# First value weights fetched before the last small loads, and the output stage joined to the block before it, in an 8-core hybrid attention layer

**Profiler page.** One profiled execution on the slowest core, in us unless ns is written; L12 is line 12 of the kernel. 1 busy time (PEld: TensorE's weight loads), 2 busy tenths in 40 slices (PEclk: granted clock), 3 DMA queues, 4 the chain that ended last, 5 costly groups with the idle time before them and its releaser, 6 DMA issues. The chain is left out here.

```text
span 382.1 us, 7049 instructions; the slowest of 8 cores (379.4 to 382.1 us)
## 1 busy us (share of the span) xinstructions
PE 357.2 (93%) x2828; PEld 348.2 (91%) x2828; DVE 279.5 (73%) x486; ACT 217.5 (57%) x387; POOL 32.4 (8%) x56
## 2 busy tenths in 40 slices
PE   2999999997899999999999999999999999968992
PEld 2999999987899999999999999999999999967881
DVE  3678988866978668677677767967866788376846
ACT  4477798745655454454545546555697787356401
POOL 8600000036300000000000000000100000000002
PEclk9999999999999999999999999999999999989997
DMA  7987850023030030301102030323438699500002
GB/s 213 297 257 245 265 174 3 0 81 153 2 110 3 3 110 2 111 0 38 74 3 111 1 111 2 115 106 111 124 120 307 230 300 306 158 0 2 0 0 110
DMA packets 6961, 41.61 MB, mean 109 GB/s; under 512 B 897, under 2 KB 1170, under 8 KB 2578
## 3 DMA queue, kind: packets, MB, share of 16 engines
q1 hardware_dynamic: 6498, 40.13, 32.0%
q10 hardware_dynamic: 432, 1.05, 0.7%
HBM read 40.13 MB, written 1.05 MB: 108 GB/s over the span
## 5 line engine op out<-in xcount | busy, mean ns | idle before, releaser
L850 ACT ACTIVATE beta<-zs 128x512 f32<-128x512 f32 x32 | 19.2, 601 | 57.8 <-PE zs L1144 55.2
L1008 DVE TENSOR_TENSOR wT_lo<-tb,wT_hi 128x512 fp32r<-128x512 f32 x32 | 22.1, 691 | 32.8 <-ACT wT_hi L879 32.4
L998 DVE TENSOR_TENSOR_SCAN prod<-keep,carry 128x256 f32<-128x256 f32 x56 | 38.9, 736 | 0.0
L879 ACT ACTIVATE wT_hi<-tb 128x512 fp32r<-128x512 f32 x32 | 19.2, 600 | 29.9 <-PE tb L1154 29.7
L1128 PE MATMUL k_ps<-wvka_hi,x_hi 128*128 128x272 f32 x112 | 33.4, 298 | 0.3 <-PEq L91 0.3
L1548 PE MATMUL mt<-kd_hi,x_hi 128*128 128x256 f32 x112 | 31.9, 285 | 0.6 <-DVE kd_lo L1427 0.6
L1128 PE MATMUL k_ps<-wvka_lo,x_hi 128*128 128x272 f32 x112 | 32.4, 289 | 0.0
L1128 PE MATMUL k_ps<-wvka_hi,x_lo 128*128 128x272 f32 x112 | 32.3, 288 | 0.0
L1128 PE MATMUL kt_ps<-x_hi,wk_hi 128*128 128x256 f32 x112 | 32.1, 287 | 0.0
L1128 PE MATMUL v_ps<-wvka_hi,x_hi 128*128 128x256 f32 x112 | 32.0, 286 | 0.0
L1128 PE MATMUL kt_ps<-x_lo,wk_hi 128*128 128x256 f32 x112 | 31.8, 284 | 0.0
(11 more groups left out here) (351 smaller groups left out, 1241.5 us busy)
## 6 DMA issues: line engine op xcount, KB each, us to landing
x_raw<-in_xT SPq DMA_DIRECT2D x7, 1024.0 KB, 4.9
x_raw<-in_x_pre SPq DMA_DIRECT2D x7, 1024.0 KB, 6.9
x_raw<-in_w_gate SPq DMA_DIRECT2D x4, 1024.0 KB, 4.8
wo_raw<-in_w_out SPq DMA_DIRECT2D x4, 1024.0 KB, 9.1
x_raw<-in_w_vka SPq DMA_DIRECT2D x2, 1056.0 KB, 7.3
x_raw<-in_x_gk SPq DMA_DIRECT2D x4, 512.0 KB, 6.3
x_raw<-in_w_own SPq DMA_DIRECT2D x2, 1024.0 KB, 6.5
third_raw<-in_w_own SPq DMA_DIRECT2D x2, 512.0 KB, 10.9
```

What stands on the lines that cost most here:

```text
L850: nc.scalar.activation(beta[:, s], z, ACT.Sigmoid, scale=SCALE)
L879: nc.scalar.activation(wT[0][:, n % 2], tb[:, :].rearrange("p (i t q) -> p i t q", i=2, t=TILES), ACT.Copy).then_inc(wt_rounded, 1)
L998: last = nc.vector.tensor_tensor_scan(prod[:, s, t, 0:OWN][:, ::-1], k, k, 1.0 if j == 0 else before[:, t, :], ALU.mult, ALU.bypass)
L1008: nc.vector.tensor_tensor(wT[1][:, n % 2], tb[:, :].rearrange("p (i t q) -> p i t q", i=2, t=TILES), wT[0][:, n % 2].bitcast(F32), ALU.sub ...
```

**Old kernel.**

| what | value |
| --- | --- |
| time, median of 3 runs (lowest to highest) | 383.67 us (383.64 to 385.42) |
| profiled execution: its time, span of its slowest core (core 7) | 383.85 us, 382.1 us |
| spans of the cores 0 to 7 | 380.7, 380.0, 379.4, 379.9, 381.1, 380.8, 380.0, 382.1 us |
| mean granted clock of the cores 0 to 7 | 0.997, 0.996, 0.995, 0.996, 0.989, 0.993, 0.996, 0.989 |
| busy on core 7: PE, DVE, ACT | 357.2, 279.5, 217.5 us (93%, 73%, 57%) |
| granted PE clock from 338.4 to 345.9 us: cores 0 to 3, 5 and 6; core 4; core 7 | 1.00; 0.79; 0.77 |
| chain that ended last, from 347.36 us on | PE without a break to 374.62 us, then DVE to 379.6 us |

**Computes.**

```python
def _layer(x, mem, w_in, w_a2, b_a, gla_nw, w_mkv, w_out, ln_g, ln_b):
    proj = x @ w_in
    ...
    # GLA: S_t = diag(a_t) S_{t-1} + k_t^T v_t,  o_t = q_t S_t
    o_gla = _gla(...)
    o_gla = o_gla * lax.rsqrt(jnp.mean(jnp.square(o_gla), axis=-1, keepdims=True) + RMS_EPS) * gla_nw
    ...
    mix = jnp.concatenate([o_gla * jax.nn.silu(gg), o_sb * jax.nn.silu(sg), o_mem * jax.nn.silu(mg)], axis=-1)
    y = mix @ w_out
    return _layer_norm(ALPHA * x + y, ln_g, ln_b)
```

**Modification.** The load of the first value weights (`wv_raw`) moves ahead of the last group of `loads` (`nw`, `ln_w`, `ln_c`); its wait and its destination stay. `finish_own` no longer opens a `Block`: its instructions go into the block that `stick_prefix` and `gla_prefix` share, which closes after it. The semaphores of `gla_prefix` live as long, and the orderings that the meeting of the engines gave are now single waits.

```diff
             for p in range(1, NPRE):
 ...
                 sp.dma_start(x_raw[p % 2], ins["x_pre"][p]).then_inc(x_loaded[p % 2], 16)
+                if p == NPRE - 1:
+                    sp.wait_ge(kd_done, K_READ + 1)
+                    sp.dma_start(wv_raw, ins["w_gv"][0]).then_inc(wv_loaded, 16)
                 if p == 1:
                     sp.wait_ge(stick["gate_ready"], len(GATE_COLS))
                     sp.wait_ge(stick["av_done"], UNITS)
                 with nc.allow_non_contiguous_dma(reason="128 weights, once"):
                     for place, src in loads[p - 1:p] if p < NPRE - 1 else loads[p - 1:]:
                         sp.dma_start(place, src).then_inc(later_loaded, 16)
-            sp.wait_ge(kd_done, K_READ + 1)
-            sp.dma_start(wv_raw, ins["w_gv"][0]).then_inc(wv_loaded, 16)
 ...
-                                            ALU.subtract)
+                                            ALU.subtract).then_inc(ahead_split, 1)
 ...
+        return dict(s_ready=s_ready, s_done=s_done, w_split=w_split, ahead_split=ahead_split, gate_taken=stick["gate_taken"])
 ...
 def finish_own(...):
-        block = ctx.enter_context(nc.Block())
 ...
+            act.wait_ge(prefix["s_ready"], 1)
             round_w(EARLY, 6)
 ...
+            dve.wait_ge(prefix["gate_taken"], len(GATE_COLS))
             update_state()
 ...
             def attend(s):
-                if s:
-                    pe.wait_ge(st_done, 1)
+                pe.wait_ge(*((st_done, 1) if s else (prefix["s_done"], 2)))
 ...
             add_to_state()
+            pe.wait_ge(prefix["ahead_split"], 1)
+            pe.wait_ge(prefix["w_split"], EARLY + 1)
             for n, k in enumerate(AHEAD):
 ...
-        gla_prefix(...)
-        merged.close()
-        middle.close()
-        finish_own(...)
+        prefix = gla_prefix(...)
+        middle.close()
+        finish_own(..., block, prefix)
+        merged.close()
```

More of the change, by code:

```diff
@@ L1228, in stick_prefix, with gla_prefix @@
                     low_done=low_done, low_copied=low_copied, near_loaded=load_done(NPRE + NG + 1), units=NUNIT)
-def gla_prefix(nc, ins, x_hi, x_lo, x_words, wk, k_all, ga_all, ident, later, w2, low_0, low_t, low_words, k_ps, gate, gv, mem_out, o_sb, w_raw, w_early, late, loads, block, stick):
+def gla_prefix(nc, ins, x_hi, x_lo, x_words, wk, k_all, ga_all, ident, later, w2, low_0, low_t, low_words, k_ps, gate, gv, mem_out, o_sb, w_raw, w_early, late, loads, block, sems, stick):
     with ExitStack() as ctx:
@@ L1241, in gla_prefix @@
         ps = lambda n, s: ctx.enter_context(nc.psum_tensor(n, s, F32))
-        sem = lambda n: ctx.enter_context(nc.semaphore(n))
+        sem = lambda n: sems.enter_context(nc.semaphore(n))
         X_AT = lambda p: (NPRE + len(GATE_COLS) + 1 + p) % 2
@@ L1281, in gla_prefix @@
         v1_ready, v1_taken = sem("v1_ready"), sem("v1_taken")
-        mem_turned, ahead_gated, ahead_rounded = (sem(n) for n in ("mem_turned", "ahead_gated", "ahead_rounded"))
+        mem_turned, ahead_gated, ahead_rounded, ahead_split = (sem(n) for n in (
+            "mem_turned", "ahead_gated", "ahead_rounded", "ahead_split"))
         mem_ps = logit[1][:, :].rearrange("p (a t) -> p a t", t=P)
@@ L1639, in subtract_references, with finish_own @@
                                    ALU.subtract)
-def finish_own(nc, ident, gate, gv, qs, att, kd, end_decay, o_sb, k_all, x_hi, x_lo, wk, w_raw, w_early, late, x_own, nw, ln_w, ln_c, out):
+def finish_own(nc, ident, gate, gv, qs, att, kd, end_decay, o_sb, k_all, x_hi, x_lo, wk, w_raw, w_early, late, x_own, nw, ln_w, ln_c, out, block, prefix):
     AHEAD = range(GLA_H, KC)
@@ L1952, in hybrid_layer @@
                  (ln_w[:, :], ins["ln_g"][0].partition_broadcast(P)), (ln_c[:, :], ins["ln_b"][0].partition_broadcast(P))]
-        gla_prefix(nc, ins, x_hi, x_lo, x_raw, wk, k_all, ga_all, ident, later, w2_parts, low_0, low_t, low_words, k_ps, gate, gv, mem_out, o_sb, w_raw, w_early, late, loads, block, stick)
+        prefix = gla_prefix(nc, ins, x_hi, x_lo, x_raw, wk, k_all, ga_all, ident, later, w2_parts, low_0, low_t, low_words, k_ps, gate, gv, mem_out, o_sb, w_raw, w_early, late, loads, block, sems, stick)
+        middle.close()
+        finish_own(nc, ident, gate, gv, qs, att, kd, end_decay, o_sb, k_all, x_hi, x_lo, wk, w_raw, w_early, late, x_own, nw, ln_w, ln_c, out, block, prefix)
         merged.close()
-        middle.close()
-        finish_own(nc, ident, gate, gv, qs, att, kd, end_decay, o_sb, k_all, x_hi, x_lo, wk, w_raw, w_early, late, x_own, nw, ln_w, ln_c, out)
 def build_program(nc):
```

**Predicted.** PE was taken to bound the kernel, with both idle times on the path; core 0's span of 380.7 - 1.53 - 1.53 = 377.6 us plus 1.75 us gave 379.4 us, range 378.0 to 381.6.

**Effect.** New time over old: 0.9903, so faster.

The changed kernel takes 379.71 us (median of 4 runs, 379.54 to 380.02) against 383.65 us before (median of 4 runs): 3.9 us less, ratio 0.9903, 95% interval 0.9877 to 0.9929. The profiled execution took 380.02 us with a span of 378.3 us; core 0 is now the slowest. The spans of the cores 0 to 7 are 378.3, 377.5, 377.4, 375.9, 378.0, 375.9, 378.1 and 377.8 us.

A forecast was written before the change was run, and what follows sets the result against it.

The forecast's parts named there:

- two waits of PE: PE idle ahead of the value product and of the last stage: 3.01 + 1.53 us on core 7, both to go.
- the sum: Core 0 sets the end: span 380.7 - 1.53 - 1.53 = 377.6 us, plus 1.75 us between span and time, 379.4 us.
- about 1.5 us of slow clock: Value product on core 7: 7.4 us against 5.96 us on core 0; about 1.5 us more saved if the clock stays up.
- near 328 us: Landing of the value weights, if issued at about 317.1 us right behind an input load.
- about 329.5 us: When ACT can use the value weights, the product that reads their place being done.
- The LayerNorm vectors: Issued behind the value weights, they land where the weights did, before ACT asks for them.
- the strongest way to the other side: Queued transfers share DMA engines, weights land late, only the block's 1.53 us goes: 382.1 us, within 0.5%; chance of same 0.08.
- 2 us of independent work: At the block's closing, the 0.87 us state copy on DVE hides behind about 2 us of PE work not needing it.

**Why the prediction was right.**

The forecast was 379.4 us, 1.1% less, because two waits of PE would go; 379.71 us and 1.0% were measured, and 379.32 us in a second set of runs. Both waits went. Two things in the sum were off, a size and the choice of the core, and that the number came so near is in part luck.

**The cause.** The gain is two idle times of PE on the path to the end, and a slow clock behind one of them: on the slowest core 3.01 us until the late value weights were rounded and split, 1.53 us where the block closed, and about 1.5 us of slow clock; neither idle time is there on any core in two profiles of the changed kernel. With the load of the value weights moved alone, the time fell by 0.54% (0.22 to 0.86%); with the last stage in the shared block alone and the load at its old place, by 0.41% (0.09 to 0.74%); with both, by 0.97% and 0.85% in two measurements. These intervals overlap; what rules out that one part gives all is the trace: with the load moved alone all eight cores still idled 1.5 us at the block, and with the block shared alone up to 1.0 us ahead of the value product (the product of `mt` and the value weights). The kernel before with the weights issued still later, behind all other loads, took 0.50% more, and PE idled 1.5 us more on average, so the landing of the weights is what sets the start of the value product when it is late.

**The value weights.** The prediction had them land near 328 us and in use from about 329.5 us. Core 7 of the changed kernel starts its score products 1.8 us later than in the profile of before (89.0 against 87.2 us); the weights landed 10.9 us behind their issue at 318.95 us, at 329.9 us, and ACT took them at 331.55 us, when PE was done with the place. Less those 1.8 us they are 328.1 and 329.75 us, and both figures hold to 0.3 us. The LayerNorm vectors, issued behind, held nothing up. So the strongest way to the other side, that the weights still land late and only the 1.53 us of the block go, did not come: no core of the changed kernel waited for them. The Trainium skill, "DMA: Bandwidth & Descriptors", section "Queues, rings and completion order", says that each DMA engine consumes its descriptors in ring order, and that completion is still not first in, first out by issuing engine. The trace agrees with the first half: moved ahead of 1 MB of LayerNorm vectors, the same 1 MB lands 0.7 to 3.7 us sooner after its issue, 2.2 us on average over the eight cores (12.8 to 10.6 us), and it is issued 1.6 us sooner as well. No run here shows the second half.

**The idle times, a little undersized.** The sum took the idle time that the rows name, 1.53 and 1.53 us on core 0, so 3.06 us. From the start of the last product of `mt` to the start of the last stage core 0 took 345.96 - 336.66 = 9.30 us before and 343.60 - 337.65 = 5.95 us after, 3.35 us less. A product is shown as 0.28 us long but the next starts 0.12 us behind its start, so idle time counted from the shown end is too short. By starts the first gap shrank from 1.81 to 0.12 us and the second from 1.80 to 0.21 us, 1.69 and 1.59 us instead of 1.53 twice; the last 0.07 us lie behind the first value product, which the second follows more slowly when PE has stood idle. The step that the prediction left out worked the other way: it took the start-up of core 0 as given, and that was 1.0 us later in the profile of after (89.8 against 88.8 us). 380.7 - 3.35 + 1.0 = 378.35 us is the span that was measured (378.3), where 377.6 us had been forecast.

**Which core sets the end.** Core 7, the slowest before, was behind for two reasons: 3.0 us idle ahead of the value product, the longest of the eight, and a granted clock of 0.77 in it, where the product took 7.28 us instead of 5.74 us. Its time from the first score product to the end was 294.9 us and is 288.8 us now. Of these 6.1 us the kernel's time shows only 3.9 us, since core 0, which starts its score products (queries times keys, ahead of all that the change touches) latest, at 89.8 us, now sets the end. The prediction had named core 0, but by its own subtraction this was the wrong core: core 3 had a span of 379.9 us and idled only 0.33 and 1.53 us, which leaves 378.0 us, and the cores 5 and 6 come to 377.8 and 377.7 us, all above the 377.6 us of core 0. Carried through, the sum gives 378.0 + 1.75 = 379.8 us. That core 0 came last in the profile is luck of its start: in the other three executions behind the 379.71 us the cores 2 and 4 and, level, 0 and 7 were last, with spans of 377.8 to 378.1 us. In a second profile of the kernel before seven cores lost at most 0.7 us to the late weights and one 2.4 us, and that one was the slowest of the eight. A wait that is long on a few cores only thus costs the whole kernel, since its time is that of the slowest; the gain showed as 3.9 us in one set of runs and 3.3 us in the other.

**The clock.** A clock that fell in the value product was seen on 4 of the 10 cores that idled 1.7 us or more ahead of it, over the profiles of all runs, and on none of the 54 that idled less, among them the 8 whose idle time was filled with products that nobody reads. The mean clock of a core over the kernel, below 0.993 in the profiles only where it fell in that product, extends this to all executions: with the weights issued later it is below 0.993 in 24 of 80 core records, and with the same load and the idle time filled in none of 80. With the weights moved ahead, alone or with the block, it is in 2 of 168 (both 0.992), and no profile shows what those two did. So idle PE is what brings the clock down in the value product; what decides between falling and not behind the same 2.50 us of idle time on two cores isn't shown. On core 7 of the kernel before the granted clock was 0.50 (1.2 of 2.4 GHz) from 339.5 to 343.0 us, from 1.1 us after PE had resumed; the products started 0.21 us apart instead of 0.12 us. The Trainium skill, "TensorE: Matmul & The Clock Gate", section "Part 1: The HAM clock gate", says that an idle array is throttled to half rate and that activity releases it; the fall behind idle time and the return within the product agree.

**The block.** Closing it cost 1.5 us of idle PE on every core and in every profile that has it (1.52 to 1.53 us), and nothing of it came back as a new wait: the copy of the state and the updates behind it, on DVE, end before PE asks for them, as the prediction's 2 us of independent work had said.

**What to carry to other kernels.**

Issue loads of one queue in the order in which the path needs them; a load that nobody waits for yet can delay one that is waited for when it stands ahead of it, here at the cost of up to 3 us of the engine at the bottleneck. Where stages share nothing but a meeting of all engines, a few waits on exactly what the next stage reads replace it, if the engine at the bottleneck has work that needs none of them. With several cores, first subtract each core's start-up, and then compare the rest: a spread of 2.4 us between the cores shrank to 0.3 us here, and the waits could be read from it to a few tenths of a microsecond.

**What the runs showed of the hardware.**

The same products behind the same 2.50 us of idle time ran at a granted clock of 0.80 on one core and 1.00 on another, in one execution. The landing of one 1 MB load at the same place in the queue made PE idle between 0 and 3.0 us, over the 24 records of cores in three profiles (two of the kernel before, one with only the block shared). Queued behind other loads that 1 MB took 8.4 to 14.6 us from issue to landing, and with nothing ahead of it 4.7 to 6.6 us. And the first score product starts between 86.4 and 89.8 us over all cores of the eight profiles, which is the greatest part of the difference between cores in the changed kernel (375.1 to 378.3 us).
